# RWKV prefix of a hybrid decoder trunk on 8 cores: one joint inverse for two tiles in a tail of 40 steps, fp32r low-rank products, sums on TensorE and the first weights in flight

## The chip, the cores and the metric

The kernel runs on all 8 cores of one Trainium2 chip, as one program. The metric is the device time of the slowest core in microseconds (us). Engines are named as in the profile: PE (TensorE), DVE (VectorE), ACT (ScalarE), POOL (GpSimd), SP (SyncE, which here only issues DMAs); PEld is the loading of the stationary operand, beside PE.

## The reference

2048 tokens of width 1024 go through one layer: RMS norm, one input projection, RWKV-7 time mixing and banded attention, output projection, MLP, a gated embedding and a final norm. What matters here is the recurrence and what feeds it:

```python
z = rms_norm(x, norm_mix_g) @ w_in
zs = token_shift(z[..., :RWKV_COLS], mu_shift)          # z + (z of the token before - z) * mu
w = -softplus(-(w0 + tanh(xw) @ w_up)) - 0.5            # xw: 64 columns of zs
a = sigmoid(a0 + xa @ a_up)                             # xa: 64 columns of zs
kk = (k * k_k) / norm of its head;   k = k * (1 + (a - 1) * k_a)
# per head, token after token, 64x64 state:
state = state * exp(-exp(w)) - (state @ kk) (kk * a)^T + v k^T
```

## The kernel before, in words

Each core owns 256 tokens. Since the recurrence runs over all tokens, each core also works through a prefix of 1792 tokens ahead of its own (for the cores with fewer tokens before them, the program is the same), and keeps of it only the state. `prefix_state` (L309) is this prefix plus the projection of the core's own tokens; what follows it, the mixing of the own tokens, the output projection and the MLP, isn't touched by the change.

**Blocks.** The prefix has 7 blocks of 256 tokens, two tiles of 128 each, four chunks of 64. A block makes 9 projections z0 to z8 of 128 features: z0 the 128 low-rank inputs (xw above, xa below), z1 to z4 the keys, z5 to z8 the values. Each is 8 slices of the width times 3 matmuls 128x256 (high·high, high·low, low·high in fp32r, L524, L525, L526), so 216 matmuls a block, cut in 6 pieces (`PIECES`). ACT multiplies each by mu (L775), DVE adds the shifted part and so empties the PSUM bank (`zs`, L978). Inside the projections stand eight fp32 matmuls of the low-rank factors (L541, jobs w0 to w3 for the decay, a0 to a3 for a; the table `INSIDE`), read by ACT's sigmoids (L796), and the sums of squares of the keys' heads (L548).

**Token norms.** ACT loads rows of x by its own DMA queue (L726), squares and sums them (L730), takes the root (L737, with a table load), DVE the reciprocal (L931); PE turns it into a row (L494), DVE copies that out of PSUM (L940) and scales the eight slices of x (L949); ACT rounds them to the high half (L746, two halves of 1024), POOL subtracts for the low half (L1157, eight).

**Tiles.** After a block, its two tiles go one after another: `front` (11 steps) turns beta, alpha, v and kappa token-major (L561), makes the score products (L585, L589), runs five levels of a block inverse (PE L599 with 32x32 matmuls, then DVE L1056, L1058, L1062, each waiting for the one before), and the corner (L607, L615). `back` (11 steps) of the tile before runs in step with it: b' (L638), the turn of the state (L647), k' (L653), gain (L661), and for each chunk the growth of the state (L627), which DVE scales (L1101). DVE also adds the identity to the turn (L1107) and kappa to k' (L1111).

**Order.** Every engine's program is written out by `prefix_program` (L290). `weave` (L265) merges two streams by place: the 63 steps of block b+1 evenly spaced, and the 22 steps of the tiles of block b at `FRONT_AT`. After the last block the tiles are woven with the own projection, at `LAST_TILES`. Engines wait for each other by counting semaphores (`Marks`).

**First weights.** `load_weights` (SP, L418) brings 512 KB a projection into one of two buffers `raw`; ACT rounds it (`high`, L719), DVE subtracts (`low`, L926); the third load waits until the first buffer is read, and so on, all in block 0. From block 1 on the halves are resident.

Of the kernel before, what the change touches and what calls it, by code (L numbers as in the profile page):

```python
# [186 lines left out]
def whole_program(begin, mix, fin):  # L187
# [4 lines left out]
    for _ in fin(0):  # L192
# [14 lines left out]
INSIDE = {1: {3: "inv"}, 2: {2: "w0", 4: "a0"}, 3: {2: "w1", 4: "a1"}, 4: {2: "w2", 4: "a2"}, 5: {2: "w3", 4: "a3"}, 7: {5: "norm"}}  # L207
PRE_STEPS = [step for i in range(len(PRE_F)) for r in range(PIECES)
             for step in ([(INSIDE[i][r], 0)] if r in INSIDE.get(i, {}) else []) + [(f"z{i}", r)]] + [("end", 0)]
K_OF_PIECE = np.array_split(range(DK), PIECES)  # L210


def when(job, lag):

    last = max(i for i, (j, _) in enumerate(PRE_STEPS) if j == job)
    return min(last + lag, len(PRE_STEPS) - 1)

SUM_GROUPS = [range(0, 2), range(2, 4), range(4, 9), range(9, 14), range(14, 16)]  # L220
# [12 lines left out]
TOK_PE = ["inv"]
SUM_ACT = [m for g, ts in enumerate(SUM_GROUPS) for m in [*(f"ss{n}" for n in ts), f"rms{g}"]]
SUM_DVE = upto("rinv", len(SUM_GROUPS))
TOK_ACT = ["hi0", "hi1"]
TOK_DVE = ["row", *upto("xn", DK)]
TOK_POOL = ["lo0", "lo1"]
PRE_POOL = ["kappa"]
FRONT_PE = ["beta", "alpha", "v", "kappa", "score", *upto("mz", LEVELS), "q", "x21"]  # L240
FRONT_ACT = ["alpha_t", "v_t", "kappa_t", "q", "x21"]
FRONT_DVE = (["beta_t", "init", "up0", "m0", "corner", "ak", "z0"] + [f"{s}{l}" for l in range(1, LEVELS - 1) for s in ("up", "m", "z")]
             + [f"up{LEVELS - 1}", f"m{LEVELS - 1}", "one", "inv_t", "inv", "x64"])
# [21 lines left out]
def weave(*streams):  # L265
# [9 lines left out]
FRONT_SHARE = [3, 3, 2, 3, 3, 3, 3, 3, 2, 2, 2]  # L275
FRONT_AT = [(sum(FRONT_SHARE[:i]) + 0.2) / sum(FRONT_SHARE) for i in range(FRONT_STEPS)]


def tiles(ts, front, back):

    for t in ts:
        before = back(t - 1) if t else None
        for _ in front(t):
            if before:
                next(before)
# [2156 lines left out]
```

## Time and profile before

| | us |
|---|---|
| three runs | 1004.76, 1007.16, 1046.39 (median 1007.16) |
| the profiled execution | 1005.43 |
| span of its slowest core (6) in the profile | 1003.6 |
| spans of the eight cores | 986.9 to 1003.6 |
| PE busy | 851.5 (85%) |
| DVE, ACT, POOL busy | 558.9, 424.9, 87.7 |

The profiled execution takes 1005.43 us, of which 1003.6 are the span that the trace covers and 1.8 lie around it. Places are given in us from the span's start. A matmul's own duration in the trace is longer than the distance to the next one, since matmuls are pipelined; what a matmul costs is read from the distance of starts.

### The profile page before, as it was taken

Reading aid. Unit: us, or ns where it says so; the run is one execution under the profiler, and the core shown is the slowest. Engines: PE = TensorE matmul, PEld = TensorE weight load, DVE = VectorE, ACT = ScalarE, POOL = GpSimd, SP = SyncE. Lnnn points to the kernel's source line nnn. Section 1 sums busy time; section 2 is a strip of 40 time slices with the busy share of each in tenths; the row PEclk is TensorE's granted clock in tenths of the full one; section 3 lists DMA queues with packets and bytes.
Section 4 is the critical chain, followed back from the end, with each engine's and each line's share of the span. In section 5 each row is a group of like instructions: output and inputs, shape, how many; then the busy total and the mean of one; then the engine's idle time right before and its main releaser. Section 6 shows DMA issues by size and latency. Waiting matters only on the chain. (4 is left out here: it accounts for less than half of the span.)

```text
span 1003.6 us, 32331 instructions; the slowest of 8 cores (986.9 to 1003.6 us)
## 1 busy us (share of the span) xinstructions
PE 851.5 (85%) x14744; PEld 755.3 (75%) x14744; DVE 558.9 (56%) x1050; ACT 424.9 (42%) x777; POOL 87.7 (9%) x112
## 2 busy tenths in 40 slices
PE   0477988998999999989989999355659899999996
PEld 0456877877878888879889999344548889898975
DVE  1423562644644753673574661299975656565656
ACT  2465552463562452542543421342114545454565
POOL 0221210101101201210210000000000000000000
PEclk9877997998998997997999999576668999999998
DMA  6550101111010000100003501750104355655742
GB/s 193 153 175 30 44 3 50 40 44 44 25 45 2 24 24 3 45 3 2 4 25 98 157 30 35 155 182 3 45 3 134 130 202 173 201 185 176 227 168 85
DMA packets 61236, 84.49 MB, mean 84 GB/s; under 512 B 8587, under 2 KB 47404, under 8 KB 61100
## 3 DMA queue, kind: packets, MB, share of 16 engines
q1 hardware_dynamic: 55808, 73.27, 23.8%
q10 hardware_dynamic: 5292, 9.16, 3.0%
q8 instruction: 116, 1.90, 0.8%
q14 instruction: 20, 0.16, 0.1%
HBM read 78.60 MB, written 4.19 MB: 82 GB/s over the span
## 5 line engine op out<-in xcount | busy, mean ns | idle before, releaser
L524 PE MATMUL pre_ps<-pre_h_hi,pre_w_hi 128*128 128x256 f32 x504 | 171.2, 340 | 9.5 <-POOL pre_h_lo L1157 6.5
L525 PE MATMUL pre_ps<-pre_h_lo,pre_w_hi 128*128 128x256 f32 x504 | 154.1, 306 | 0.0
L526 PE MATMUL pre_ps<-pre_h_hi,pre_w_lo 128*128 128x256 f32 x504 | 153.6, 305 | 0.0
L524 PEld LDWEIGHTS pre_ps<-pre_h_hi,pre_w_hi 128*128 128x128 f32 x504 | 107.5, 213 | 32.9 <-issue 23.9
L525 PEld LDWEIGHTS pre_ps<-pre_h_lo,pre_w_hi 128*128 128x128 f32 x504 | 108.7, 216 | 0.0
L526 PEld LDWEIGHTS pre_ps<-pre_h_hi,pre_w_lo 128*128 128x128 f32 x504 | 108.0, 214 | 0.0
L2008 DVE TENSOR_TENSOR w_first<-raw,w_first 128x1024 fp32r<-128x1024 f32 x55 | 67.0, 1220 | 32.1 <-ACT w_first L1798 32.1
L1798 ACT ACTIVATE w_first<-raw 128x1024 fp32r<-128x1024 f32 x55 | 58.0, 1055 | 44.4 <-PE ps L1679 41.2
L599 PEld LDWEIGHTS pre_ps<-pre_xx,pre_ax 32*32 32x32 f32 x4480 | 45.9, 107 | 31.2 <-DVE pre_ax L1062 22.1
L599 PE MATMUL pre_ps<-pre_xx,pre_ax 32*32 32x32 f32 x4480 | 53.7, 196 | 18.0 <-DVE pre_ax L1062 17.9
L1157 POOL TENSOR_TENSOR pre_h_lo<-pre_xt,pre_h_hi 128x256 fp32r<-128x256 f32 x64 | 49.9, 812 | 216.6 <-ACT pre_h_hi L746 216.5
L775 ACT ACTIVATE pre_shifted<-pre_ps,par 128x256 f32<-128x256 f32 x63 | 29.7, 471 | 81.0 <-PE pre_ps L526 80.8
L541 PE MATMUL pre_ps<-pre_lz,lora 64*128 64x256 f32 x112 | 41.1, 449 | 14.2 <-DVE pre_kz L978 14.2
L702 PE MATMUL pre_ps<-pre_h_hi,pre_w_hi 128*128 128x256 f32 (+2 forms) x176 | 52.0, 295 | 0.0
L704 PE MATMUL pre_ps<-pre_h_hi,pre_w_lo 128*128 128x256 f32 (+2 forms) x176 | 49.5, 281 | 0.0
L703 PE MATMUL pre_ps<-pre_h_lo,pre_w_hi 128*128 128x256 f32 (+2 forms) x176 | 49.5, 281 | 0.0
L1051 DVE TENSOR_TENSOR pre_xx<-pre_ps,pre_raw 128x256 f32<-128x256 f32 x14 | 5.9, 425 | 75.8 <-PE pre_ps L589 75.8
L1711 PE MATMUL ps<-act_hi,w_first 128*128 128x256 f32 x168 | 47.3, 282 | 0.0
L1714 PE MATMUL ps<-act_lo,w_first 128*128 128x256 f32 x168 | 47.3, 281 | 0.0
L1715 PE MATMUL ps<-act_hi,w_first 128*128 128x256 f32 x168 | 47.2, 281 | 0.0
L1178 POOL TENSOR_TENSOR pre_ka<-pre_kz,pre_av 128x256 f32<-128x256 f32 x28 | 28.9, 1061 | 189.3 <-DVE pre_kz L1021 161.8
L1056 DVE TENSOR_TENSOR pre_xx<-pre_ps,pre_xx 128x256 f32<-128x256 f32 x56 | 23.6, 421 | 37.3 <-PE pre_ps L599 37.3
(334 smaller groups left out, 2043.4 us busy)
## 6 DMA issues: line engine op xcount, KB each, us to landing
raw<-in_w_ff_up SPq DMA_DIRECT2D x32, 512.0 KB, 4.3
raw<-in_w_ff_down SPq DMA_DIRECT2D x32, 512.0 KB, 4.6
pre_xt<-in_x_t SPq DMA_DIRECT2D x8, 1024.0 KB, 5.3
pre_xk<-in_x ACTq DMA_DIRECT2D x14, 512.0 KB, 3.8
pre_raw<-in_w_in SPq DMA_DIRECT2D x9, 512.0 KB, 8.5
raw<-in_w_out SPq DMA_DIRECT2D x8, 512.0 KB, 5.1
raw<-in_w_gate SPq DMA_DIRECT2D x8, 512.0 KB, 3.6
zT<-pre_kz SPq DMA_DIRECT2D x18, 128.0 KB, 1.7
```

Source lines behind the costliest of these rows:

```text
L524: T.matmul(dst, wh, hi[:, k, :], start=(k == 0), stop=False)
L525: T.matmul(dst, wh, lo[:, k, :], start=False, stop=False)
L526: mm = T.matmul(dst, wl, hi[:, k, :], start=False, stop=(k == DK - 1))
L599: mm = T.matmul(ps[sub32(i), Z, (l % 2) * 256 + h * SUB:(l % 2) * 256 + (h + 1) * SUB], ax[sub32(i), h, :], xx[sub32(i), 1, h, :], start=T ...
L702: T.matmul(dst, wh, hi[:, k, ts], start=(k == 0), stop=False)
L703: T.matmul(dst, wh, lo[:, k, ts], start=False, stop=False)
L704: mm = T.matmul(dst, wl, hi[:, k, ts], start=False, stop=(k == DK - 1))
L1157: o = G.tensor_tensor(hT[b % 2][1][:, k, :], xt[:, k, :], hT[b % 2][0][:, k, :].bitcast(F32), ALU.subtract)
L1711: mm = T.matmul(ps[:, bank, 0:OWN], wh, act_hi[:, k, :], start=(k == 0), stop=False)
L1714: T.matmul(ps[:, bank, 0:OWN], wh, act_lo[:, k, :], start=False, stop=False)
L1798: S.activation(w_split[n % 3][0], raw[:, n % 4, :], ACT.Copy).then_inc(w_hi_done, 1)
L2008: V.tensor_tensor(w_split[n % 3][1], raw[:, n % 4, :], w_split[n % 3][0].bitcast(F32), ALU.subtract).then_inc(w_lo_done, 1)
```

## The change

Only `prefix_state`, the tables above it and `prefix_program` change.

- **Order.** The tiles' two streams become one tail of 40 steps (`TAIL`), placed at (n + 0.3)/40 of the next block; with the last block at 0.9 of that in the own projection. In a block's stream the jobs of `BEHIND` stand behind a whole projection.
- **Joint inverse.** Both tiles go through the five levels together: a level is one run of 64 fp32 matmuls 32x32 on PE in place of 32 (the trace counts each fp32 matmul twice: 128 in place of 64), and DVE's three operations a level are 128x512 in place of 128x256. There are five level steps a block in place of ten.
- **Low-rank products.** Each fp32 matmul w/a pair of L541 becomes six fp32r matmuls (three products, two halves of 64 rows), halves in two banks (`SIDE`), behind z1 to z4. `lz` is split in high and low for it.
- **Sums on TensorE.** The identity is added to the turn by a matmul of `eye`, kappa to k' by a matmul of `ka` with the identity (8 fp32 matmuls 128x128 a block); kappa is no longer turned or copied. ACT copies turn and k' (L846).
- **Token norms.** Rows of x come by SP's queue into buffers of the block; mean and a Newton root of 12 small operations run on POOL, the first guess is two bit operations on DVE; DVE scales from PSUM; high and low go in four quarters.
- **First weights.** Seven of nine are loaded at once into buffers not yet in use, the last two into `raw` when it is free.

```diff
-INSIDE = {1: {3: "inv"}, 2: {2: "w0", 4: "a0"}, 3: {2: "w1", 4: "a1"}, 4: {2: "w2", 4: "a2"}, 5: {2: "w3", 4: "a3"}, 7: {5: "norm"}}
+BEHIND = {1: ["lora0"], 2: ["lora1"], 3: ["lora2"], 4: ["lora3"], 5: ["norm", "inv"]}
+LOWS = 4
...
+TAIL = [(0.000, "front0"), (0.015, "evac0"), (0.035, "score0"), (0.055, "mask0"), (0.085, "front1"), (0.100, "evac1"), (0.125, "score1"), (0.145, "mask1"),
...
+TAIL_AT = [(n + 0.3) / len(TAIL) for n in range(len(TAIL))]
...
-FIRST_TILES, LAST_TILES = 0.3, 0.85
+OWN_TAIL = 0.9
...
-            weave((block(b + 1), evenly(len(PRE_STEPS))), (tiles(ts, front, back), places))
+            weave((block(b + 1), evenly(len(PRE_STEPS))), (tail(b), TAIL_AT))
...
                 def load_weights(i):
-                    if i >= 2:
-                        sp.wait_ge(w_lo_done, i - 1)
+                    if i >= 7:
+                        sp.wait_ge(w_lo_done, 9 - i)
...
-                            T.matmul(dst, lora[rows, f * P:(f + 1) * P], lz[rows, :], start=True, stop=True).then_inc(pre_pe.mark(job), 1)
+                            for n, (w, z) in enumerate(((lora_hi, lz_hi), (lora_hi, lz_lo), (lora_lo, lz_hi))):
+                                for a in range(2):
+                                    mm = T.matmul(SIDE[a], w[half64(a), of], z[half64(a), :], start=(n == 0), stop=(n == 2))
...
+                    def level(l):
+                        after(tl_dve, f"m{l}")
...
+                        for h in range(PB_TILES * HEADS):
+                            for i in range(4):
+                                mm = T.matmul(ps[sub32(i), Z, h * SUB:(h + 1) * SUB], ax[sub32(i), h, :], xs[sub32(i), h, :], start=True, stop=True)
+                        mm.then_inc(tl_pe.mark(f"mz{l}"), 1)
...
+                    def turn_and_kprime(u):
+                        after(tl_act, f"bp{u}")
...
+                        for c in range(2):
+                            T.matmul(ps[:, G0 + c, 0:PAIRS * HD].rearrange("p (f k) -> p f k", f=PAIRS), eye[:, 0:P],
+                                     eye[:, P:].unsqueeze(1).broadcast_to([P, PAIRS, HD]), start=True, stop=False)
...
+                            T.matmul(ps[:, V0, f * P:(f + 1) * P], ka[:, f, u * P:(u + 1) * P], ident, start=True, stop=False)
...
+                def norm_newton(b):
...
+                    for i in range(3):
...
+                        G.tensor_tensor(t, y, y, ALU.mult).then_inc(sum_pool.mark(f"square{i}_{b}"), 1)
...
+                        G.tensor_tensor(t, t, m, ALU.mult).then_inc(sum_pool.mark(f"product{i}_{b}"), 1)
...
+                        G.tensor_scalar(t, t, -0.5, 1.5, ALU.mult, ALU.add).then_inc(sum_pool.mark(f"factor{i}_{b}"), 1)
...
+                        G.tensor_tensor(y, y, t, ALU.mult).then_inc(sum_pool.mark(f"root{i}_{b}"), 1)
```

**The inverse levels on DVE.** Before, within a block of the steady part: `pre_xx` holds one tile's matrices, `pre_ps` is what PE has made of a level.

```order
L1056 TENSOR_TENSOR pre_xx<-pre_ps,pre_xx 128x256
L1058 TENSOR_TENSOR pre_xx<-pre_xx,con 128x256
L1062 STREAM_TRANSPOSE pre_ax<-pre_xx 128x256
L940 COPY pre_rms_row<-pre_ps 128x256
L931 RECIPROCAL pre_stat<-pre_stat 128x2
L949 SCALAR_TENSOR_TENSOR pre_xt<-pre_xt,par,pre_rms_row 128x256
L1056 TENSOR_TENSOR pre_xx<-pre_ps,pre_xx 128x256
L1058 TENSOR_TENSOR pre_xx<-pre_xx,con 128x256
L1062 STREAM_TRANSPOSE pre_ax<-pre_xx 128x256
```

After, at the same place; `pre_xs` holds both tiles' matrices, `pre_up` the masked part.

```order
L1087 TENSOR_TENSOR pre_xs<-pre_ps,pre_xs 128x512
L1051 TENSOR_TENSOR pre_up<-pre_xs,con 128x512
L1053 STREAM_TRANSPOSE pre_ax<-pre_up 128x512
L991 SCALAR_TENSOR_TENSOR pre_kz<-pre_ps,pre_omu,pre_shifted 128x256
L1087 TENSOR_TENSOR pre_xs<-pre_ps,pre_xs 128x512
L1051 TENSOR_TENSOR pre_up<-pre_xs,con 128x512
L1053 STREAM_TRANSPOSE pre_ax<-pre_up 128x512
```

Each level's three operations are twice as wide; the scaling of the next x has moved away from between them.

**ACT at the turn from z5 to z6.** Before: `pre_av` and `pre_sw` are the sigmoids, `pre_ends` and the rows after it the exponentials.

```order
L796 ACTIVATE pre_av<-pre_ps,par 128x256
L818 ACT_TABLE_LOAD
L818 ACTIVATE pre_ends<-pre_cum 128x16
L820 ACTIVATE pre_sw<-pre_cum 128x16x64
L824 ACTIVATE pre_ka<-pre_cum 128x1024
L775 ACTIVATE pre_shifted<-pre_ps,par 128x256
```

After: the three rows L846 are the copies of turn and k' of tile 0 and of b' of tile 1.

```order
L805 ACTIVATE pre_av<-pre_ps,par 128x256
L813 ACTIVATE pre_kkr<-pre_kz,par 128x256
L814 ACTIVATE pre_be<-pre_kz,par 128x256
L846 ACTIVATE pre_raw<-pre_ps 128x512 x3
L773 ACTIVATE pre_shifted<-pre_ps,par 128x256
L819 ACT_TABLE_LOAD
L819 ACTIVATE pre_ends<-pre_cum 128x16
L822 ACTIVATE pre_sw<-pre_cum 128x16x64
L825 ACTIVATE pre_cum<-pre_cum 128x16x64
```

The copies for the tail now stand ahead of the exponentials, and the third of them waits for PE's b' of tile 1.

**PE between two levels.** After, in the middle of the inverse (before, two levels of one tile had 3, 6 or 15 such matmuls and steps of the other tile between them).

```order
L585 MATMUL pre_ps<-pre_xs,pre_ax 32x32 x64
L510 MATMUL pre_ps<-pre_h_hi,pre_w_hi 128x256
L511 MATMUL pre_ps<-pre_h_lo,pre_w_hi 128x256
L512 MATMUL pre_ps<-pre_h_hi,pre_w_lo 128x256
L510 MATMUL pre_ps<-pre_h_hi,pre_w_hi 128x256
L511 MATMUL pre_ps<-pre_h_lo,pre_w_hi 128x256
L512 MATMUL pre_ps<-pre_h_hi,pre_w_lo 128x256
L510 MATMUL pre_ps<-pre_h_hi,pre_w_hi 128x256
L511 MATMUL pre_ps<-pre_h_lo,pre_w_hi 128x256
L512 MATMUL pre_ps<-pre_h_hi,pre_w_lo 128x256
L585 MATMUL pre_ps<-pre_xs,pre_ax 32x32 x64
```

Only matmuls of the next block's projections stand between the levels now.

## Rows read from the trace of the kernel before

**Rows 1.** Windows of the span, core 6: PE, PEld, DVE, ACT, POOL, clock, DMA
```profile
core 6: us, PE busy (x) PEld busy (x) DVE busy (x) ACT busy (x) POOL busy (x), PEclk, DMA share, GB/s
0.00:31.00 31.00, 2.13 (x5) 0.52 (x5) 8.16 (x25) 9.72 (x14) 4.55 (x9) 1.00 0.58 162
31.00:102.00 71.00, 49.22 (x270) 43.11 (x271) 23.39 (x35) 37.58 (x64) 13.09 (x17) 0.78 0.40 124
...
401.50:473.20 71.70, 68.52 (x1569) 60.73 (x1566) 39.81 (x81) 29.39 (x57) 11.77 (x14) 0.90 0.06 17
...
545.00:631.00 86.00, 85.39 (x1745) 80.64 (x1743) 40.29 (x74) 23.79 (x42) 0.00 (x0) 1.00 0.25 74
```
**Rows 2.** Timeline: z0 emptied in blocks 0, 1, 6, then in the own projection
```profile
38.14 0.46 DVE L978 SCALAR_TENSOR_TENSOR pre_lz<-pre_ps,pre_omu,pre_shifted 128x256 f32<-128x256 f32 x1
...
103.27 0.48 DVE L978 SCALAR_TENSOR_TENSOR pre_lz<-pre_ps,pre_omu,pre_shifted 128x256 f32<-128x256 f32 x1 [2.15 <-ACT pre_shifted L775]
...
474.43 0.47 DVE L978 SCALAR_TENSOR_TENSOR pre_lz<-pre_ps,pre_omu,pre_shifted 128x256 f32<-128x256 f32 x1
...
538.92 0.47 ACT L898 ACTIVATE pre_shifted<-pre_ps,par 128x256 f32<-128x256 f32 x1 [2.50 <-PE pre_ps L704]
```
**Rows 3.** Timeline of the first 31 us, all engines
```profile
17.25 1.06 ACT L730 ACTIVATE pre_xk<-pre_xk 128x1024 f32<-128x1024 f32 x1 [10.87 <-DMA pre_vt<-in_x]
...
23.72 3.25 DVE L949 SCALAR_TENSOR_TENSOR pre_xt<-pre_xt,par,pre_rms_row 128x256 f32<-128x256 f32 x8
...
26.66 6.85 POOL L1157 TENSOR_TENSOR pre_h_lo<-pre_xt,pre_h_hi 128x256 fp32r<-128x256 f32 x8 [26.21 <-ACT pre_h_hi L746]
...
30.90 0.55 PE L524 MATMUL pre_ps<-pre_h_hi,pre_w_hi 128*128 128x256 f32 x1 [6.46 <-POOL pre_h_lo L1157]
```
**Rows 4.** Waits in 31 to 102 us: total, times, longest
```profile
DVE pre_w_lo L926 <- ACT pre_w_hi L719: 33.4, 7, 8.3
...
ACT pre_w_hi L719 <- DMA pre_raw<-in_w_in: 10.6, 2, 6.1
```
**Rows 5.** The page's DMA issues: count, KB each, us to landing
```profile
pre_raw<-in_w_in SPq DMA_DIRECT2D x9, 512.0 KB, 8.5
```
**Rows 6.** ACT's table loads in 60 to 520 us
```profile
L818 ACT ACT_TABLE_LOAD x7 | 9.0, 1283 | 0.1
```
**Rows 7.** Timeline of PE in a steady block: levels, projections, low-rank product
```profile
403.10 0.75 PE L599 MATMUL pre_ps<-pre_xx,pre_ax 32*32 32x32 f32 x64
...
404.29 0.28 PE L526 MATMUL pre_ps<-pre_h_hi,pre_w_lo 128*128 128x256 f32 x1
404.41 0.28 PE L524 MATMUL pre_ps<-pre_h_hi,pre_w_hi 128*128 128x256 f32 x1
...
405.31 0.75 PE L599 MATMUL pre_ps<-pre_xx,pre_ax 32*32 32x32 f32 x64
...
408.50 0.70 PE L541 MATMUL pre_ps<-pre_lz,lora 64*128 64x256 f32 x2
409.13 0.75 PE L599 MATMUL pre_ps<-pre_xx,pre_ax 32*32 32x32 f32 x64
```
**Rows 8.** PE's groups in 401.5 to 473.2 us: busy, mean ns, idle before
```profile
L599 PE MATMUL pre_ps<-pre_xx,pre_ax 32*32 32x32 f32 x640 | 7.5, 194 | 2.6 <-DVE pre_ax L1062 2.6
...
L561 PE MATMUL pre_ps<-con,pre_ka 128*128 128x128 f32 x8 | 1.2, 273 | 0.0
```
**Rows 9.** DVE's groups in 401.5 to 473.2 us
```profile
L1058 DVE TENSOR_TENSOR pre_xx<-pre_xx,con 128x256 f32<-128x256 f32 x10 | 4.3, 432 | 0.3
...
L1088 DVE TENSOR_TENSOR pre_akm<-pre_ps,con 128x512 f32<-128x512 f32 x3 | 2.1, 692 | 0.1
```
**Rows 10.** A wait of PE in the timeline, and the window behind it
```profile
448.93 0.75 PE L599 MATMUL pre_ps<-pre_xx,pre_ax 32*32 32x32 f32 x64 [1.22 <-DVE pre_ax L1062]
...
453.00:456.00 3.00, 3.00 (x41) 2.71 (x41) 0.43 (x2) 0.24 (x1) 0.62 (x1) 0.50 0.02 5
```
**Rows 11.** POOL's groups in 0 to 545 us
```profile
L1193 POOL TENSOR_TENSOR pre_raw<-con,pre_q 128x256 f32<-128x256 f32 x14 | 8.7, 619 | 47.7 <-issue 30.7 <-DVE pre_xx L1051 13.6 <-DVE pre_q L1012 3.4
L1203 POOL CAST pre_h_hi<-pre_h_hi 128x16 fp32r<-128x16 f32 x1 | 0.2, 198 | 0.0
```

More of the change, by code:

```diff
@@ L234 @@
[L234 to L243, printed above, removed]
@@ new lines @@
+place = lambda at: len(PRE_STEPS) - 1 if at == (8, 6) else PRE_STEPS.index((f"z{at[0]}", at[1]))
+here = lambda table, s: [step for at, step in table if place(at) == s]
+marked = lambda table, *others: [step for _, step in table if not step.startswith(others)]
+for _table in (BLOCK_ACT, BLOCK_DVE, BLOCK_POOL):
+    assert [place(at) for at, _ in _table] == sorted(place(at) for at, _ in _table)
+PRE_ACT = marked(BLOCK_ACT, "high", "sum")
+PRE_DVE = [m for step in marked(BLOCK_DVE, "scale", "guess") for m in (["kk_max", "q"] if step == "q" else [step])]
@@ new lines @@
+PRE_POOL = marked(BLOCK_POOL, "low", "rinv", "mean")
+TOK_PE = ["inv"]
+SUM_ACT = ["ss0", "ss1", "rms0"] + [f"ss{n}" for n in range(2, ALL_TILES)]
+NEWTON = [f"{s}{i}_" for i in range(3) for s in ("square", "product", "factor", "root")]
+SUM_POOL = [f"{s}{b}" for b in range(1, ALL_BLOCKS) for s in ("mean", *NEWTON)]
+SUM_DVE = ["rinv0"] + [f"{s}{b}" for b in range(1, ALL_BLOCKS) for s in ("half", "guess")]
+MAGIC = float(0x5F3759DF)
+TOK_ACT = upto("hi", LOWS)
+TOK_DVE = upto("xn", DK)
+TOK_LOW = upto("lo", LOWS)
@@ L273, with prefix_program @@
 evenly = lambda n: [(i + 0.5) / n for i in range(n)]
-FIRST_TILES, LAST_TILES = 0.3, 0.85
[L275 to L285, printed above, removed]
-            yield
-        assert before is None or next(before, None) is None
-def prefix_program(first, block, front, back, own):
+OWN_TAIL = 0.9
+def prefix_program(first, block, tail, own):
     for _ in first():
@@ L707, in own @@
                         yield
-                prefix_program(first, pre_block, front, back, own)
+                prefix_program(first, pre_block, tail, own)
             @block.scalar
@@ new lines, in tail @@
+                            o.then_inc(tl_act.mark("x21"), 1)
+                        if step in ("bp0", "bp1"):
+                            u = int(step[2:])
+                            after(tl_pe, f"bprime{u}")
+                            if u:
+                                after(tl_pe, "kprime0")
+                            elif b:
+                                before(tl_pe, "kprime1")
+                            else:
+                                act.wait_ge(w_lo_done, len(PRE_F))
+                            copy(f"bp{u}", bp, ps[:, V0, :])
@@ L915, in _ @@
                 act.dma_start(relb[0:BUCKETS, :], rel_bias).then_inc(ext_in, 16)
-                prefix_program(first, pre_block, front, back, own)
+                prefix_program(first, pre_block, tail, own)
             @block.vector
@@ L1145, in _ @@
                 V.memset(relb[BUCKETS:BUCKETS + 1, :], 1.0).then_inc(relb_one, 1)
-                prefix_program(first, pre_block, front, back, own)
+                prefix_program(first, pre_block, tail, own)
             @block.gpsimd
@@ L1205, in own @@
                         yield
-                prefix_program(first, pre_block, front, idle, own)
+                prefix_program(first, pre_block, tail, own)
 class TileMemory:
```

1021 lines of the change are left out of this document (502 added, 519 removed), and 8 rows, old and new, of tables (BLOCK_ACT, TAIL).

## The prediction

> **What bounds the kernel now.** I read the windows first, cut at the stages. In 545 to 631 us, the rest of the own projection, PE is busy 85.39 of 86.00 us at full clock: that stage is PE's own and nothing of the change is in it. In a steady block, 401.5 to 473.2, PE is busy 68.52 of 71.70 us, but at a granted clock of 0.90. In 31 to 102, block 0, PE is busy 49.22 of 71.00 at 0.78, while nothing else is full either (ACT 37.58), so that stretch is waits. In the first 31 us PE does next to nothing [rows 1]. So there are three places to gain: the start, block 0, and what PE loses in blocks 1 to 6.
>
> The second view is the time at which each block's z0 is emptied [rows 2]: 38.14 for block 0, 103.27 for block 1, 474.43 for block 6, and 538.92 for ACT's first reading of the own z0, about 539.5 for its emptying. Periods: 65.1 for block 0, five of 74.2 on average (371.2 in all), 65.1 for the last. I make my sum in these periods, against the profiled execution of 1005.43 us, 1.7 below the median of the runs shown.
>
> **Start.** Before, ACT gets its first rows of x at 17.25, DVE scales in 23.72 to 27, POOL makes eight low halves in 6.85 us from 26.66, and PE starts only when four are done, at 30.90 [rows 3]. After, both row tiles and x come first in SP's queue, DVE makes the low part in four quarters, and PE starts after the first quarter. The waiting parts in a row: rows at about 15, two squares 2.1, root, reciprocal and turn some 2, first two scalings 0.8, one rounding of 512 columns and one subtraction 1.3: first matmul near 21, but it then goes at the pace of the quarters and of the second weight, so z0 is emptied near 31.0 in place of 38.14: **-7.1**. Bounds: 0 if the weights' DMAs land as late as before, -10 if z0 follows the first matmul as closely as before (7.2 us).
>
> **Block 0.** Before, the chain is weights: DVE's subtraction waits 33.4 us in all for ACT's rounding, which waits 10.6 for the DMA, since a buffer must be read before the next load starts [rows 4], and a load takes 8.5 us [rows 5]. After, seven are in flight at once. What is then late next is ACT. Its list in the new block is seven roundings, two exponentials and two row sums of 1.06 (by the pass of the same size, [rows 3]), three table loads of 1.28 [rows 6], nine mu, eight sigmoids, sixteen key steps and the scalings of a, which are the same as before, and the rounding of the next x: about 37.5 us, as much as it had in the window before (37.58, [rows 1]). To it I add 8 us for the places where ACT waits for a projection just made: period 45.5 in place of 65.1, **-19.6**. Bounds: 37.5 (ACT alone, -27.6) and 54.5 (only the 10.6 of DMA wait goes).
>
> **Blocks 1 to 6, PE's work.** In the steady block 216 matmuls start 0.12 us apart (404.29, 404.41 [rows 7]): 25.9 us at full clock. The low-rank product of one half takes 0.63 from its start to the next step (408.50 to 409.13 [rows 7]), eight of them 5.0. After, there are 24 fp32r matmuls of 256 columns and 64 rows: at 0.12 each 2.9, at half of that 1.4 if the two halves, on different rows and in different banks, go side by side. I take 2.1: -2.9. Kappa's eight turns go (1.2 [rows 8]), eight fp32 matmuls of 128 columns come; nearest row is the fp32 product of 256 columns, half of 0.63 each, 2.5: +1.3 (between 0 and +2.5). The identity for the turn is four fp32r matmuls of 256 columns: +0.5. The inverse is as much work as before, 64 counted matmuls in 0.69 us twice a level. Net **-1.1** a block.
>
> On the halves side by side the trace has a hint: the 64 counted matmuls of a level, 32 columns of fp32, take 0.69 us, while at the pace of the low-rank product (0.32 for one pass of 256 columns) they would take 64 x 0.04 = 2.6; four groups of rows do run at once. The Trainium skill, "TensorEngine Tiling (Array Packing)", section on PSUM pressure among the gotchas, says that row tiles write to different banks and can't use one bank at the same time. By it the new layout with two banks is the one that overlaps, and the product is an estimated 1.4 and not 2.1 (some 4 us less over six blocks); yet the levels write one bank and overlap all the same, so the rule's price isn't borne out by that row.
>
> **Blocks 1 to 6, waits.** PE's idle time is 3.2 a steady block, 2.6 of it for DVE's part of a level [rows 1, 8]; a matmul is drawn 0.16 longer than its place (0.28 against 0.12, [rows 7]), over some 17 small waits 2.7 more: 5.9. In the new order a level costs DVE three operations of 128x512. The masking from SBUF takes 0.43 at 256 wide, and the turn beside it no less, and 0.69 is the row for 512 wide from PSUM [rows 9]; with the gaps 2.25 us, in which PE has, level by level, 1.4, 1.8, 1.1, 2.1 and 1.1 us of projections (nine matmuls are 1.1), plus 0.3 of latency: stalls of 0.55, 0.46, 1.18, 0.12, 1.18, and 0.2 at the second front, 3.7 in all. Then the turn from z5 to z6. On ACT the copy of b' of tile 1 now stands ahead of mu5, the table load and the exponentials; it waits for PE. Behind them on DVE are alpha, and behind alpha the scaling of the state, for which PE's second growth waits: 1.7, and the turn of tile 1 waits for the next such scaling behind beta: 2.8. With 0.3 at the end 8.5: **+2.6** a block. Bounds: 3.7 (no stall at the turn, -2.2) and 12 (+6).
>
> **The clock.** A mean of 0.90 over 71.7 us is about 14 us at the lower of the two levels (1.2 of 2.4 GHz), costing up to 7.2 us. It stands behind stretches in which PE waited: after a wait of 1.22 us at 448.93 the window 453 to 456 is at 0.50 throughout, with PE busy all 3.00 us [rows 10]. The new order has its waits in one third of the block, the projections elsewhere without one. I take 4.0 in place of 7.2, **-3.2** (between +1 and -7.2).
>
> So a steady block is 71.7 - 1.1 + 2.6 - 3.2 = 70.0. Blocks 1 and 2 were longer before, with ACT also doing the sums, roots and table loads; these are spread evenly now, so all five periods are 70.0: 350 in place of 371.2, **-21.2**. The last one, where the tail is in the own projection's first part, 65.1 - 1.1 + 2.6 = 66.6: **+1.5**. The own projection goes on at PE's pace (0, within 3).
>
> The root on POOL costs nothing as long as 13 small operations end in the 12 us between guess and use. Rows give 0.20 for 128x16 and 0.62 for 128x256 [rows 11]: 2.6 to 8.1. It decides from 0.92 each.
>
> **Sum:** -7.1 - 19.6 - 21.2 + 1.5 = -46.4, 1005.4 - 46.4 = 959.0. Taken with the doubt about the two halves: **958 us**.
>
> **Rivals.**
> A, the blocks gain more: the 15 us of PE work per block that is not projection is better hidden, the stalls at the turn don't come and the clock stays full: 64 to 66 a block. Then -7.1 - 19.6 - 5 x 9.2 - 3 = -76 to -66: 930 to 940, and with block 0 at its lower bound 922. For it: even spacing. Against: the levels' chain is plain in the rows.
> B, the blocks gain nothing: the stalls at the turn and at the levels keep the clock where it is, 73 to 75 a block. -26.7 + 1.5 + (-6 to +4): 974 to 984. For it: the low clock came behind a wait [rows 10], and the waits are moved, not removed.
> C, slower: the joint inverse. One chain in place of two interleaved ones makes PE wait at each of five levels, and this sets the clock low for two thirds of the block; projections then cost 2 x 0.12 there: 70 - 4 + 17.3 = 83 a block. -26.7 + 5 x 8.8 + 15 = +32: 1037. It decides from 81 a block; before, with waits of 5.9, two thirds would have had to be at the low clock, the row has a fifth.
> D, the first weights are not sooner: nine of 512 KB and 2 MB of rows and x share the DMA engines, which moved 162 GB/s in the first 31 us [rows 1], and w2 to w8 land no earlier than they are asked for now. Block 0 stays 65: 978. Against: at that rate all 8 MB are there by 50 us, and w6 is asked for near 60.
>
> **Chances.** The forecast (942 to 971) 0.50, A 0.22, B 0.20, D 0.05, C 0.03. The range goes from A's low end to B's: 922 to 982. A measurement of this kernel tells about 2% from no change, 987 to 1027. Faster 0.90; the same 0.07 (B's and D's upper ends); slower 0.03, which is C.
>
> **What would show it.** z0 of block 0 emptied near 31, of block 1 near 76.5, then every 70 us; waits of PE for the levels about 3.5 a block; for the state's scaling 4 to 5 a block in two waits; the clock 0.94 or so. The forecast is wrong if the clock in the blocks is under 0.85 (C), if waits at the turn are under 1 us and a block is below 67 (A), if ACT waits over 5 us for weights in block 0 (D), or if POOL's small operations take 0.9 us.

## The result and the profile after

The changed kernel takes 1010.6 us (median; 1007.34 to 1033.39 in 10 runs) against 1004.64 for the kernel before beside it: a ratio of 1.0064, 95% interval 1.0036 to 1.0092. It is a little slower, where 958 us was forecast. The interval excludes no change, but the difference is far below 2%. In some executions the cores of one die run at a lower clock and the time is longer (two of these ten, 1031.46 and 1033.39): every ratio, and every time in the table further down, leaves those out.

The windows of the profiled execution (core 0), cut at the same events as [rows 1, 2]; columns as there:

```profile
0.00:30.45 30.45, 10.32 (x52) 8.40 (x52) 11.59 (x31) 12.04 (x20) 0.20 (x4) 1.00 0.89 236
30.45:74.79 44.34, 37.48 (x361) 35.63 (x361) 24.83 (x40) 33.11 (x62) 14.85 (x28) 0.88 0.43 114
391.59:469.37 77.78, 67.70 (x1586) 59.95 (x1583) 33.10 (x60) 31.46 (x62) 12.23 (x27) 0.91 0.10 30
540.84:633.69 92.85, 90.07 (x1816) 84.39 (x1802) 37.15 (x54) 25.53 (x41) 0.62 (x1) 1.00 0.24 73
```

And the emptying of z0 in blocks 0, 1 and 6, and ACT's reading of the own z0, in DVE's and ACT's timeline:

```profile
30.45 0.48 DVE L991 SCALAR_TENSOR_TENSOR pre_kkr<-pre_ps,pre_omu,pre_shifted 128x256 f32<-128x256 f32 x1
74.79 0.47 DVE L991 SCALAR_TENSOR_TENSOR pre_kkr<-pre_ps,pre_omu,pre_shifted 128x256 f32<-128x256 f32 x1
469.37 0.47 DVE L991 SCALAR_TENSOR_TENSOR pre_kkr<-pre_ps,pre_omu,pre_shifted 128x256 f32<-128x256 f32 x1
540.84 0.48 ACT L909 ACTIVATE pre_shifted<-pre_ps,par 128x256 f32<-128x256 f32 x1 [1.54 <-PE pre_ps L710]
```

The result has two halves. Up to block 1 the change gains 28.5 us (103.27 became 74.79). Then five blocks take 394.6 us in place of 371.2, and the gain is gone by block 6, apart from 5 us. The rest goes behind it: the last period is 72 in place of 65, and PE's last own projection ends 164.3 us after z0 of block 6 where the kernel before needed 156.

The five blocks as one window, before (core 6) and after (core 0), show what kind of time was added:

```profile
103.27:474.43 371.16, 345.32 (x7867) 304.88 (x7866) 200.41 (x407) 161.26 (x308) 57.68 (x70) 0.90 0.09 27
74.79:469.37 394.58, 349.93 (x7914) 309.73 (x7911) 165.31 (x292) 157.54 (x306) 60.41 (x135) 0.89 0.10 29
```

PE is busy 345.3 and 349.9 us, so it stands idle 25.8 us before and 44.7 after. Of the 23.4 us more, 18.8 are idle time of PE and 4.6 are busy.

In the third window PE is busy 67.70 of 77.78 us. Where it isn't, it waits (waits of PE in 391.59 to 469.37: total, times, longest):

```profile
PE pre_ps L529 <- DVE pre_akm L1081: 2.1, 1, 2.1
PE pre_ps L607 <- DVE state L1108: 2.1, 1, 2.1
PE pre_ps L585 <- DVE pre_ax L1053: 2.0, 2, 1.0
PE pre_ps L585 <- issue: 1.9, 1, 1.9
PE pre_ps L643 <- DVE state L1108: 1.3, 1, 1.3
```

The four with a releaser are 7.5 us in sum; the kernel before had 3.2 in such a block [rows 1, 8]. The line `L585 <- issue` is a stop of 1.9 us inside a level, for which the profile shows no releaser; what makes it isn't shown by any run. With it and the small gaps PE is idle 10.1 us of this block, against 3.2. L607 and L643 are the turn of tile 1 and the second growth of tile 0, both behind the state's scaling. L585 are levels. L529 is the first low-rank product, which waits for the emptying of the banks that it shares with the score. The same block's groups for k' (busy, mean ns), and below them the group of the kernel before for its products:

```profile
L616 PE MATMUL pre_ps<-con,pre_ka 128*128 128x128 f32 x16 | 4.7, 382 | 0.0
L620 PE MATMUL pre_ps<-pre_raw,pre_akm 64*64 64x64 f32 x64 | 4.3, 266 | 0.0
```
```profile
L653 PE MATMUL pre_ps<-pre_raw,pre_akm 64*64 64x64 f32 x71 | 2.6, 218 | 0.0
```

k' is 9.0 us of busy time now, with the second tile's at the lower clock for most of it. Before it was 2.6 and the 1.2 of kappa's turns [rows 8]: 5.2 more in this block. Its inside, in PE's timeline at full clock:

```profile
350.51 0.49 PE L616 MATMUL pre_ps<-con,pre_ka 128*128 128x128 f32 x2
350.93 0.45 PE L620 MATMUL pre_ps<-pre_raw,pre_akm 64*64 64x64 f32 x8
351.31 0.49 PE L616 MATMUL pre_ps<-con,pre_ka 128*128 128x128 f32 x2
```

One matmul with the identity takes 0.42 us to the next start, eight counted products 0.38: 0.80 a pair, eight pairs 6.4 us even at full clock.

### The profile page after: what moved, and what is told of

Same layout as the page of the kernel before. It is cut to its first block and busy times, and to the rows that moved or that the text cites. A ratio compares the mean times of both kernels' runs of the same rounds, so it can differ in the third digit from the quotient of the medians.

```text
span 1009.8 us, 32463 instructions; the slowest of 8 cores (993.6 to 1009.8 us)
## 1 busy us (share of the span) xinstructions
PE 851.0 (84%) x14884; PEld 758.2 (75%) x14884; DVE 516.3 (51%) x896; ACT 419.0 (41%) x773; POOL 87.4 (9%) x195
## 5 line engine op out<-in xcount | busy, mean ns | idle before, releaser
L510 PE MATMUL pre_ps<-pre_h_hi,pre_w_hi 128*128 128x256 f32 x504 | 167.9, 333 | 8.3 <-DVE pre_h_lo L969 6.7
L1810 ACT ACTIVATE w_first<-raw 128x1024 fp32r<-128x1024 f32 x55 | 58.0, 1054 | 44.1 <-PE ps L1691 41.0
L991 DVE SCALAR_TENSOR_TENSOR pre_vz<-pre_ps,pre_omu,pre_shifted 128x256 f32<-128x256 f32 x28 | 13.5, 480 | 105.1 <-ACT pre_shifted L773 105.1
L585 PE MATMUL pre_ps<-pre_xs,pre_ax 32*32 32x32 f32 x4480 | 50.7, 199 | 18.6 <-DVE pre_ax L1053 12.5
L585 PEld LDWEIGHTS pre_ps<-pre_xs,pre_ax 32*32 32x32 f32 x4480 | 45.4, 110 | 26.1 <-DVE pre_ax L1053 16.9
L846 ACT ACTIVATE pre_raw<-pre_ps 128x512 f32<-128x512 f32 x42 | 25.0, 596 | 89.6 <-PE pre_ps L620 44.0
L1151 POOL TENSOR_TENSOR pre_h_lo<-pre_xt,pre_h_hi 128x256 fp32r<-128x256 f32 x56 | 39.1, 718 | 149.7 <-ACT pre_h_hi L738 149.7
L1087 DVE TENSOR_TENSOR pre_xs<-pre_ps,pre_xs 128x512 f32<-128x512 f32 x28 | 19.4, 692 | 49.2 <-PE pre_ps L585 49.2
L1691 PE MATMUL ps<-w_first,h_hi 128*128 128x512 f32 x108 | 43.2, 400 | 0.0
```

Source lines behind the costliest of these rows:

```text
L510: T.matmul(dst, wh, hi[:, k, :], start=(k == 0), stop=False)
L585: mm = T.matmul(ps[sub32(i), Z, h * SUB:(h + 1) * SUB], ax[sub32(i), h, :], xs[sub32(i), h, :], start=True, stop=True)
L1691: mm = T.matmul(dst, ah, wh, start=(first and k == 0), stop=False)
L1810: S.activation(w_split[n % 3][0], raw[:, n % 4, :], ACT.Copy).then_inc(w_hi_done, 1)
```

## The experiments

Eighteen kernels ran, in five groups; ratios are to the kernel before, timed beside them. It took 1000.2 to 1004.5 us from group to group, so what an edit is worth is read from the difference of two ratios, 0.01 for 10 us, and not from two times. The table's periods are read in each core's timeline at the emptying of z0, as above, and are the median over the eight cores; the last column is the time at the lower clock level in a block, from the granted clock of the records.

| kernel | time, us | ratio, 95% interval | block 0 | blocks 1 to 5, mean | z0 of block 6 to end of own z | low clock |
|---|---|---|---|---|---|---|
| before | 1004.5 | 1 | 60.9 | 72.9 | 158.0 | 12.3 |
| changed | 1009.4 | 1.0064 (1.0036 to 1.0092) | 44.2 | 76.7 | 169.9 | 11.9 |
| b1_weights | 1000.5 | 0.9991 (0.9958 to 1.0025) | 57.2 | 72.8 | 158.8 | 11.6 |
| a2_weights_two | 1006.6 | 1.0056 (1.0028 to 1.0084) | 44.6 | 76.0 | 167.4 | 11.3 |
| e2_no_kappa | 963.9 | 0.9625 (0.960 to 0.965) | 44.3 | 71.2 | 156.5 | 9.9 |
| e5_kappa_turned | 973.8 | 0.9736 (0.9703 to 0.9769) | 43.9 | 71.8 | 158.8 | 9.6 |
| e7_kappa_apart | 983.3 | 0.9822 (0.9778 to 0.9866) | 44.2 | 73.1 | 162.8 | 8.9 |
| e3_turn | 979.6 | 0.9786 (0.9738 to 0.9834) | 45.7 | 70.9 | 164.2 | 7.2 |
| e4_lora_later | 992.2 | 0.9908 (0.9881 to 0.9935) | 41.3 | 75.2 | 164.2 | 13.0 |
| e8_kappa_turn | 955.1 | 0.9566 (0.9517 to 0.9615) | 45.9 | 68.7 | 158.3 | 6.8 |
| e6_all | 941.7 | 0.9417 (0.937 to 0.9463) | 42.9 | 66.5 | 153.9 | 4.4 |
| a3_listed | 957.0 | 0.9562 (0.9519 to 0.9606) | 44.6 | 67.7 | 159.2 | 2.0 |
| g1_head_listed | 1006.3 | 1.0058 (1.0025 to 1.0091) | 44.9 | 76.2 | 169.2 | 11.6 |
| g2_end_listed | 975.4 | 0.975 (0.9727 to 0.9772) | 44.1 | 71.3 | 161.4 | 4.8 |
| g6_level0 | 998.4 | 0.9956 (0.9921 to 0.999) | 44.2 | 74.6 | 165.7 | 9.9 |
| g5_level0_end | 961.9 | 0.9627 (0.9563 to 0.9692) | 43.7 | 68.9 | 161.5 | 2.0 |
| g4_kappa_listed | 936.4 | 0.9346 (0.9332 to 0.9361) | 44.4 | 65.8 | 151.4 | 2.0 |
| g3_kappa_lora_listed | 936.6 | 0.9349 (0.9321 to 0.9376) | 42.4 | 66.3 | 150.5 | 2.7 |
| e9_all_listed | 929.3 | 0.9284 (0.9249 to 0.9319) | 43.5 | 65.2 | 149.7 | 2.7 |
| e10_all_room | 926.9 | 0.9256 (0.9215 to 0.9297) | 44.3 | 64.7 | 149.5 | 2.4 |

### PE's work on k'

With the matmuls with the identity left out; this kernel leaves kappa out of k':

```diff
-                            T.matmul(ps[:, V0, f * P:(f + 1) * P], ka[:, f, u * P:(u + 1) * P], ident, start=True, stop=False)
```

> The changed kernel with the eight matmuls of kappa with the identity (L616) left out; k' is then without kappa. Theory (work): in the changed kernel's steady block these eight and the 32 products between them (L620) hold PE for about 8 us, from start to next start, where the products alone held it 2.1 before; each of the eight switches the array from 128x128 to 64x64 and back. Left out, a block is 5 to 6 us shorter, seven tails: 35 to 42 us less than the changed kernel, so about 970. Rival (waits): the chain of the tail sets the pace and PE's work only fills it; then 0 to 10 us less.

Measured 963.9. The theory holds, and more strongly than its 35 to 42 us: 44 by the ratios. The same, with the whole computation kept:

```diff
+                        for f in range(PAIRS):
+                            mm = T.transpose(ps[:, Z, f * P:(f + 1) * P], ka[:, f, u * P:(u + 1) * P], ident)
...
-                            copy(f"kp{u}", kp, ps[:, V0, :])
+                            copy(f"kp{u}", bt[:, u, :], ps[:, Z, :])
...
+                            V.tensor_tensor(kp, ps[:, V0, :], bt[:, u, :], ALU.add).then_inc(tl_dve.mark(f"kp{u}"), 1)
```

> The changed kernel with kappa turned by eight single-pass transposes into the levels' free bank, copied by ACT into the buffer of beta, and added to k' by DVE in place of ACT's copy; the whole computation is there. Theory (work): transposes about 0.15 each, 1.2 a block, and the products back at 2.1: 3.3 in place of 8 us, so 4.5 a block, 30 us in all, about 980. Rival (waits): no more than 5 us less, as ACT copies as often as before and DVE has 0.7 us twice a block more in the chain of the tail.

Measured 973.8, a gain of 33 us. Its groups for k' in 143.71 to 215.44 us (a block again):

```profile
L624 PE MATMUL pre_ps<-pre_raw,pre_akm 64*64 64x64 f32 x64 | 2.3, 221 | 0.0
...
L618 PE MATMUL pre_ps<-con,pre_ka 128*128 128x128 f32 x8 | 1.3, 286 | 0.0
```

3.6 us in place of 9.0. What makes it dear, the switch between array shapes or fp32 itself, was asked with the matmuls in the place of these transposes:

> As the kernel with kappa turned apart (974 us), but with the eight fp32 matmuls with the identity in the place of the transposes, all four of a tile in a row into the levels' bank, and the 32 products behind them. Theory (the switching costs: a 128x128 matmul between groups of eight 64x64 products leaves neither overlapped): the eight cost about 0.32 each here, as forecast, the products go back to 2.1, and the time is 978 to 986. Rival (fp32 alone costs): the eight still take 0.5 each and the time is nearer 1000 than 974.

Measured 983.3, and in a block (224.98 to 297.72):

```profile
L618 PE MATMUL pre_ps<-con,pre_ka 128*128 128x128 f32 x16 | 3.2, 364 | 0.0
L624 PE MATMUL pre_ps<-pre_raw,pre_akm 64*64 64x64 f32 x64 | 2.3, 221 | 0.0
```

The 3.2 us are a mean over both levels of the clock. In PE's timeline the first tile's four matmuls run at full clock and the second tile's four at the lower one:

```profile
261.16 1.16 PE L618 MATMUL pre_ps<-con,pre_ka 128*128 128x128 f32 x8
262.25 1.15 PE L624 MATMUL pre_ps<-pre_raw,pre_akm 64*64 64x64 f32 x32
263.33 0.39 PE L510 MATMUL pre_ps<-pre_h_hi,pre_w_hi 128*128 128x256 f32 x1
...
279.96 2.07 PE L618 MATMUL pre_ps<-con,pre_ka 128*128 128x128 f32 x8
281.96 1.15 PE L624 MATMUL pre_ps<-pre_raw,pre_akm 64*64 64x64 f32 x32
```

At full clock four in a row take 1.09 us, 0.27 each, and the 32 counted products behind them 1.08: 2.17 us for a tile, where alternating they take four times 0.80, 3.2. So the alternation costs 1.0 us a tile and 2.1 a block at full clock, and fp32 matmuls in place of single-pass transposes some 1.0 a block (four transposes take 0.59 in e5_kappa_turned, 199.10 to 199.69). In time, by the ratios, e7_kappa_apart gains 24 us on the changed kernel and loses 9 against the transposes. The theory on the switching holds.

### The turn from z5 to z6

```diff
-((5, 3), "kk_sq3"), ((6, 0), "mu5"), ((6, 0), "ends"), ((6, 0), "p_exc"), ((6, 1), "p_inv"),
+((5, 3), "kk_sq3"), ((5, 5), "ends"), ((5, 5), "p_exc"), ((5, 5), "p_inv"), ((6, 0), "mu5"),
...
-((6, 4), "scale3"), ((6, 5), "beta"),
+((6, 4), "scale3"), ((7, 0), "scale4"), ((7, 0), "beta"),
```

> The changed kernel with ACT's exponentials ahead of the copies for tile 1 and of mu5, and beta behind the sixth scaling of DVE, so that the scaling of the state is not behind alpha and beta. Theory (waits at the turn): the two waits of PE for the state's scaling, 1.45 and 2.1 us a block, fall to under 0.5 each; 3 us a block, 20 us in all, about 990. Rival: the waits move to the projections that follow (z7 waits for mu5's bank, z0 for the scaled x), and the time stays within 5 us of 1010.

Measured 979.6: 28 us, for two waits of 3.4 in sum. In a block of it (283.88 to 355.57) neither L607 nor L643 is among PE's waits any more, and the clock is at 0.95:

```profile
283.88:355.57 71.69, 65.25 (x1586) 58.07 (x1583) 32.48 (x59) 31.57 (x62) 12.35 (x27) 0.95 0.10 32
```

Over the cores a block is 5.8 us shorter. The surplus over the waits is the clock: 7.2 us at the lower level in a block where the changed kernel has 11.9, half of the difference in time. The kernel with this and kappa turned, and the one with all three edits:

> Two of the three edits, kappa turned apart and the turn from z5 to z6. Theory: 37 and 31 us add, 937 to 948. Rival: overlap, 955 to 970.

> The changed kernel with all three edits: kappa turned apart, the turn from z5 to z6 put in order, and the first low-rank product two pieces of z2 later. Theory (three separate losses, each with its own place on PE): the gains add, 37 and 31 us as measured alone and about 10 for the low-rank product: 925 to 940. Rival (one chain, shortened once): the gains overlap and the time stays at 955 to 970.

Measured 955.1: the sum of two falls, at the near end of the rival's range; by the ratios it is 50 us where the two alone are 33 and 28. And 941.7, just outside the 925 to 940 of separate losses, far from the rival's 955 to 970; 65 us where the three alone are 77. The gains add in part.

### The first low-rank product

```diff
+PRE_STEPS.remove(("lora0", 0))
+PRE_STEPS.insert(PRE_STEPS.index(("z2", 2)), ("lora0", 0))
...
-((2, 1), "sw0"), ((2, 2), "av0"),
+((2, 2), "sw0"), ((2, 3), "av0"),
```

> The changed kernel with only the first low-rank product moved two pieces later, behind the first level, since its two banks are those of the score, which DVE empties last of all in the mask step. Theory: the wait of 2.27 us in every block for DVE's copy of the lower score goes, a shorter one of 0.6 for the first level stays: 1.7 a block, 12 us in all and more if the clock stays up behind it: 990 to 999. Rival: the wait moves to the first level in full and ACT's sigmoid comes late for z3: 1008 to 1012.

Measured 992.2, inside the theory's range, though not by the clock. The wait of 2.1 us is gone, the levels wait 0.6 more, and blocks 1 to 5 are 1.5 shorter each, while the time at the lower clock in them grew, 11.9 to 13.0. The rest came in block 0 (2.9 us) and behind block 6 (5.7).

### The first weights

The kernel before with seven loads at once (`place_of` and `load_weights` as in the change, the table of the relative bias moved out of the way), and the changed kernel with two buffers:

```diff
-                    if i >= 7:
-                        sp.wait_ge(w_lo_done, 9 - i)
+                    if i >= 2:
+                        sp.wait_ge(w_lo_done, i - 1)
```

> The kernel before with only the first weights in flight: seven loads at once into buffers of the tiles, the last two when the first buffers are read. Theory (the start and block 0 of the change work as forecast, the loss is in blocks 1 to 6): block 0's period falls from 65 to about 50, the steady blocks stay at 71.5; 1004.6 - 15 = 990. Rival (nothing of the start reaches the end, since a later block gives it back): 1000 to 1005.

> The changed kernel with the first weights through two buffers again, each load waiting until the buffer is read, as in the kernel before; rows and x stay first in the queue. Theory (the loads in flight carry block 0): block 0 goes from 44 to 60 us, time 1010 + 16 = 1026. Rival (the order of rows, sums and quarters carries it, as the kernel before with the loads in flight gained only 3 us): block 0 within 5 us of 44, time 1010 to 1015.

Both speak against the theory. (The first lands in its rival's range, but by another way: what block 0 gains, the start has lost.) In the kernel before, loads in flight bring block 0 from 61 to 57 and z0 3 us later; ACT no longer waits for weights but for rows of x, which share the DMA engines with them (waits in 30 to 98 us of b1_weights):

```profile
DVE pre_w_lo L926 <- ACT pre_w_hi L719: 29.0, 6, 11.4
...
ACT pre_xk L730 <- DMA pre_xk<-in_x: 11.3, 2, 6.3
```

In the changed kernel two buffers are as good as seven: 44.6 against 44.2, with one wait of ACT for a weight of 1.1 us behind z0:

```profile
ACT pre_w_hi L721 <- DMA pre_raw<-in_w_in: 1.1, 1, 1.1
```

So the 17 us of block 0 don't come from the weights. They come from what the two kernels still differ in: rows by SP's queue ahead of all weights, four row sums in block 0 in place of five, no root and no table load for it, and the rounding of a weight three pieces earlier. Which of these carries how much wasn't taken apart.

### Even spacing

The table `TAIL` has a number beside each step, which the change doesn't use. Using it:

```diff
-TAIL_AT = [(n + 0.3) / len(TAIL) for n in range(len(TAIL))]
+TAIL_AT = [at for at, _ in TAIL]
```

> The changed kernel with the tail's steps at the places written beside them in the table in place of evenly spaced ones (levels 0.06 of a block apart in place of 0.05; the rest closer). Theory (the two remaining waits at levels are the number of projection matmuls between them, 9 where DVE needs the time of 19): the wait with 12 between becomes none, the ones with 9 stay; the time within 5 us of 1010. Rival (even spacing is itself the loss): 20 us or more faster.

Measured 957.0. The theory falls and the rival holds: this line alone is worth 50 us. A block of it has the instructions of the changed kernel's block, 13 us less time than the one shown above (9 on the mean of five), and a clock at 1.00 throughout:

```profile
213.60:278.83 65.23, 62.63 (x1584) 55.82 (x1583) 33.17 (x59) 31.58 (x61) 12.21 (x27) 1.00 0.11 35
```

PE's waits in it, the two over 0.2:

```profile
PE pre_ps L585 <- DVE pre_ax L1053: 1.6, 4, 0.5
PE pre_ps L607 <- DVE state L1108: 0.4, 1, 0.4
```

Part of the reason is in DVE's timeline at the turn, first the changed kernel's:

```profile
441.31 1.23 DVE L1028 SCALAR_TENSOR_TENSOR pre_al<-pre_kkr,pre_sw 128x1024 f32<-128x1024 f32 x1 [1.64 <-ACT pre_sw L822]
442.45 0.42 DVE L1108 TENSOR_TENSOR state<-pre_ps,pre_ends 128x256 f32<-128x256 f32 x1
...
443.56 1.22 DVE L1031 TENSOR_TENSOR pre_kz<-pre_kz,pre_cum 128x1024 f32<-128x1024 f32 x1
...
445.48 1.67 DVE L1035 TENSOR_TENSOR pre_be<-pre_kz,pre_be 128x1024 f32<-128x1024 f32 x1
447.07 0.41 DVE L1108 TENSOR_TENSOR state<-pre_ps,pre_ends 128x256 f32<-128x256 f32 x1
```

and with the places of the table:

```profile
253.98 0.42 DVE L1108 TENSOR_TENSOR state<-pre_ps,pre_ends 128x256 f32<-128x256 f32 x1 [8.15 <-PE pre_ps L643]
...
255.77 1.23 DVE L1028 SCALAR_TENSOR_TENSOR pre_al<-pre_kkr,pre_sw 128x1024 f32<-128x1024 f32 x1 [0.60 <-ACT pre_sw L822]
256.91 0.42 DVE L1108 TENSOR_TENSOR state<-pre_ps,pre_ends 128x256 f32<-128x256 f32 x1
...
259.95 1.65 DVE L1035 TENSOR_TENSOR pre_be<-pre_kz,pre_be 128x1024 f32<-128x1024 f32 x1
```

The scaling of the state (L1108) stands ahead of alpha (L1028) the first time and ahead of beta (L1035) the second. At 0.72 and 0.755 of a block it does; at 0.7575 and 0.8075 it comes behind them. Four kernels took the places apart, by the condition in this line: `n < 8` in g1, `n >= 22` in g2, `n == 8` in g6, and `n == 8 or n >= 22` in g5.

```diff
-TAIL_AT = [(n + 0.3) / len(TAIL) for n in range(len(TAIL))]
+TAIL_AT = [TAIL[n][0] if n < 8 else (n + 0.3) / len(TAIL) for n in range(len(TAIL))]
```

> The changed kernel with only the first eight steps of the tail (the two fronts, scores and masks) at the places of the table, the other 32 evenly spaced. Theory (even spacing brings the mask of tile 1 0.04 of a block later, behind which the first low-rank product waits): the wait of 2.27 us a block goes, as in the kernel with that product moved (992), so 985 to 995. Rival (the loss of even spacing is in the last steps alone): 1005 to 1010.

> The changed kernel with only the last 18 steps (from b' of tile 0 on) at the places of the table, the others evenly spaced. Theory (even spacing brings the scaling of the state behind alpha, beta and the scalings of x on DVE; 0.72 and 0.755 became 0.76 and 0.81 of a block): the waits of 1.45 and 2.1 us go, as in the kernel with the turn put in order (980), so 972 to 985. Rival (the end of the own projection is what the places serve): blocks as in the changed kernel, the time 1000.

> The changed kernel with one number of the evenly spaced places put back to the table's: the first level at 0.200 in place of 0.2075 of a block. On PE this exchanges one place: the first level now stands ahead of the first low-rank product. Theory (with even spacing the low-rank product, which waits for DVE's last step of the mask and for the low half of its input, holds up the level behind it): the wait of 2.1 to 2.3 us becomes one under 1 us; as with that product moved (992), 988 to 998. Rival (it needs the whole tail at the table's places): 1004 to 1011.

> As above, and the last 18 steps at the places of the table. Theory (these two places are all that even spacing costs): 953 to 962, as with every step at the table's places (957). Rival (some step between them matters too): 966 to 977.

g1: 1006.3, the theory falls. The first low-rank product is as late as before, now by another releaser (waits in 227.76 to 303.43):

```profile
PE pre_ps L529 <- DVE pre_lz_lo L1005: 1.7, 1, 1.7
```

g2: 975.4, as expected, with the waits at the turn down to 0.4; by the ratios this is 31 of the 50 us. g6: 998.4, just above its 988 to 998, for one exchange of neighbours on PE; its wait at the first level is 1.1 us and not under 1, as a block of it has three waits for levels of 3.1 us in all. g5: 961.9, and by the ratio 6 us behind the kernel with every step at the table's places. The intervals of the two overlap, so the time doesn't decide between theory and rival. The trace shows a difference: its block (216.75 to 283.72) has

```profile
PE pre_ps L585 <- DVE pre_ax L1053: 3.1, 3, 1.1
```

for the levels, where 1.6 stand above. So the last eighteen steps and the first level's place are 44 of the 50 us; whether the steps between are worth the rest is open.

The places with the other edits:

> The changed kernel at the places of the table (957) with kappa turned apart. Theory (PE's work on k' is a loss of its own: 2.5 to 3 us a block at full clock, over seven tails): 957 - 19 = 938. Rival (with the waits gone the work is hidden or the clock gives nothing back): 950 to 957.

> Kappa turned apart, the first low-rank product moved, the tail at the places of the table, and ACT's and DVE's order at the turn as in the change. Theory (the places of the table do what the reordered turn did): as the kernel with all three edits at these places (929), 925 to 933. Rival (both help): 935 to 945.

> The kernel with all three edits (942 us) and the tail at the places of the table. Theory: within 6 us of 942 either way, as the gaps between levels are 15, 9, 15, 9 matmuls in place of 9, 9, 12, 9. Rival (the places were chosen for the turn and fit it better): 925 to 935.

> The kernel with all three edits, with each step of the levels given 1.8 times the room of the others: 15, 12, 21 and 15 projection matmuls between levels. Theory (the levels' waits are a matter of fill): waits for the levels fall from about 3 to under 1 us a block, the clock stays up more, and the time is 920 to 932. Rival (the steps behind the levels are then too close and wait in their turn): 940 to 950.

Measured 936.4, 936.6, 929.3, 926.9. Kappa turned is worth 22 us with the waits gone, as g4's theory had it, so PE's work is a loss of its own. Blocks 1 to 5 give 1.9 each of it, less than the 2.5 to 3 expected, and the stretch behind z0 of block 6 gives 7.8. g3 falls to its rival: moving the low-rank product adds nothing at the table's places, and they don't do all that the reordered turn did. e9 is as its rival had it, 925 to 935: with the reordered turn the places still give 13 us. e10 gives the levels more room (`ROOM`, 1.8 for steps 8 to 16, 1 for the others) without the table's places, is in its theory's range and is the fastest kernel here, 7.4% below the kernel before and 8% below the changed one, computing the same. In its block (206.31 to 271.09) PE is busy 61.73 of 64.78 us.

## Why the prediction was wrong

**The start: right.** PE's first matmul of a projection was forecast near 21 and came at 21.5, z0 of block 0 near 31 and came at 30.45, a gain of 7.7 against 7.1.

**Block 0: the number right, the reason wrong.** Forecast 45.5, measured 44.3, a gain of 20.8 in place of 19.6. But the step "after, seven are in flight at once" isn't what carries it: two buffers give the same block, and seven in the kernel before give 4 us, which the start loses again. The sum came out by luck as well: ACT is busy 33.1 us and not 37.5, with four row sums where two were counted, and waits 11.2 and not 8.

**PE's work a block: mis-sized.** The low-rank product came out as forecast. From its first start to the level behind it are 0.56 us (PE's timeline of the changed kernel), four of them 2.2, against 2.1:

```profile
397.65 0.39 PE L529 MATMUL pre_ps<-pre_lz_hi,pre_lora_hi 64*128 64x256 f32 x2 [2.10 <-DVE pre_akm L1081]
...
398.21 1.57 PE L585 MATMUL pre_ps<-pre_xs,pre_ax 32*32 32x32 f32 x110
```

Six matmuls at 0.12 would be 0.72, three pairs side by side 0.36: the halves overlap in part. The 1.4 that the estimate by the Trainium skill gave ("TensorEngine Tiling (Array Packing)", the gotcha on PSUM pressure) isn't borne out, nor is the 2.9 of no overlap. Kappa was forecast at +1.3 with bounds 0 and +2.5. Measured at full clock it is 6.4 in place of 2.1 and 1.2: +3.1, and +5.2 in the busy time of the block shown, where most of the second tile's runs at the lower clock. The matmul itself wasn't priced too low (0.27 in a row, 0.32 forecast). What failed is that it was priced as if it stood alone: among 64x64 products each takes 0.42, and eight products behind it 0.38 in place of 0.27.

The net of PE's work came out near the forecast all the same, by luck. In the two steady blocks (71.70 and 77.78 us, about 14 us at the lower clock in each) PE is busy 68.5 and 67.7: -0.8, where -1.1 was forecast. What kappa took, steps that had been put at nothing gave back, the sums of squares among them, before and after:

```profile
L548 PE MATMUL pre_ps<-pre_heads,pre_xk 128*128 128x2 f32 x16 | 3.2, 330 | 0.0
L537 PE MATMUL pre_ps<-pre_heads,pre_be 128*128 128x2 f32 x16 | 1.9, 252 | 0.0
```

So kappa's work is a cost that could be avoided, while most of what makes the changed kernel's blocks longer than those before is idle time (18.8 of the 23.4 us above).

**The waits: a step that failed, +6.9 and not +2.6.** The forecast had 3.7 for levels and the second front, 4.5 at the turn and 0.3. Measured were 2.0 and 3.4, and 2.1 for the low-rank product, whose banks it hadn't looked at: 7.5 with a releaser against 8.5. But the 5.9 that it set against them for the kernel before was 3.2 in the rows plus 2.7 for the drawn ends of matmuls at some 17 small waits, and for the new order no small waits were added. And stops without a releaser, 1.9 us in this block and none in the one before, weren't foreseen. PE's idle time in the block went from 3.2 to 10.1.

**The clock: the other step that failed, 0 and not -3.2.** "I take 4.0 in place of 7.2" had no row behind it. The time at the lower level stayed, 11.9 us a block against 12.3. It fell to 7.2 with the two waits at the turn gone, and to 2.0 with all steps at the table's places. It doesn't follow the sum of the waits, though: with PE's work on k' left out and the waits as they were it is 9.9, with the low-rank product's wait gone it is 13.0, and the kernel before had 12.3 with 25.8 us of idle time in five blocks where the changed one has 44.7. Which waits bring the lower clock, and which don't, isn't shown.

These two steps are 7.5 of the 7.8 us by which that block missed its 70.0. The rival B named this ("the waits are moved, not removed"), and the measured blocks, 76.7 over the cores and 78.9 on the slowest, are beyond its 73 to 75; C had the sign, by a mechanism that didn't come, since the levels' waits are 2.0 us and a block is not at 83.

**The own projection: forecast at 0, within 3.** From z0 of block 6 to the end of the own z it is 11.9 us more over the cores, where +1.5 was forecast for the whole stretch. Two tails lie in this stretch, with all their k' and waits, and only one was counted. e2_no_kappa gives back 13.4 of it.

**What the order of the instructions could have shown.** The prediction read the two waits at the turn from the order of ACT's and DVE's instructions. What it didn't ask is whether they come from the new steps or from their spacing. The runs say from the spacing: moved by 0.04 to 0.05 of a block, two small operations change places with two long ones, and both waits are there or nearly gone.

## What to carry to other kernels

Places in a merged order are not neutral: a step of 0.4 us which the recurrence waits for must stand ahead of the 1.2 to 1.7 us operations around it, and one even grid for all steps loses that. Look up each operation of the critical recurrence in its engine's order, and what stands right before it. Price a wait on TensorE with the clock that may stand behind it: here removing 3.4 us a block at the turn gave 5.8, but removing another of 2.1 gave 1.5, with 0.6 of it back at the levels. Compare idle time before and after by one measure, with the same correction on both sides. And a sum that is moved from an engine with room (DVE) to the one that bounds the stage is paid for there: here 3 us a block at full clock, and 5 in the changed kernel.

## What was not expected of the hardware

- The same instructions in a block ran at a granted clock of 0.91 with 7.5 us of waits that have a releaser, and at 1.00 with 2.0 us of them; busy time of PE fell from 67.7 to 62.6 us with it.
- A 128x128 fp32 matmul of 128 columns takes 0.27 us in a row of four and 0.42 among 64x64 products; eight counted products take 0.38 behind such a matmul, where 32 in a row take 1.08: 0.048 each against 0.034.
- Loads of 512 KB landed in 7.9 to 12.7 us (by buffer) with seven in flight, and in 4.7 (median of nine) with two buffers in the same kernel; both were soon enough.
